# A sparse-attention decoder layer on eight cores: x loaded in chunk order, ScalarE copies the compressed results, three score banks and one filling bank

### Which function is being tuned?

```python
def hybrid_layer(x, ...):                       # x 4 x 2048 x 2048
    hn = rmsnorm(x, norm_g)
    (q, kc, vc, ks, vs, kw, vw, g_nsa, z_attn,
     u, c_c, c_b, z_conv, g_merge) = split(hn @ w_in + b_in)
    kcb = silu(blocks(kc + pe_k) @ w1_k) @ w2_k     # compressed keys, 127 blocks of 32 rows, step 16
    vcb = silu(blocks(vc + pe_v) @ w1_v) @ w2_v
    o_cmp, p_cmp = softmax_attention(q, kcb, vcb)   # 16 heads of 128, 4 groups of keys
    idx = top8(overlap(p_cmp), blocks of 64 rows)   # first, current and last block forced
    o_sel = softmax_attention(q, ks[idx], vs[idx])
    o_win = softmax_attention(q, kw, vw, window 512)
    gb = sigmoid(g_nsa)
    o_attn = gb[0] * o_cmp + gb[1] * o_sel + gb[2] * o_win
    y_attn = (o_attn * silu(z_attn)) @ p_attn
    y_conv = (c_b * (conv3(c_c * u) + conv_b) * silu(z_conv)) @ p_conv
    gm = sigmoid(g_merge)
    return rmsnorm(x + (gm[0] * y_attn + gm[1] * y_conv) @ w_o, final_g)
```

### Which lines change?

- The x tiles are loaded and worked in the order 0, 2, 4, 6, 1, 3, 5, 7, 8, 10, ..., and a chunk of kc or vc starts when its four tiles are through; the tiles from the fifth on wait for panels.
- The w2 matmuls follow after both w1 streams, with the branch gates (gn) between them; the gates go ahead of the first queries instead of behind the values, and the first group's values are woven around the first unit's compressed attention.
- ScalarE, not VectorE, copies c0 and c1 out of PSUM, with one copy each; VectorE's chain works on the copy in SBUF.
- The ring has three banks; the filling chunks have one (bank 7) instead of two, and leave the last of their steps free.
- The compressed attention of the next unit is issued later in a unit, its selection one item earlier in the longer ones.
- The last result (o of unit 31) and the waits at the end of the attention come after the first chunks of the z gate.

```diff
-FILL_BANKS = (2, 7)
+FILL_BANK = 7
...
-    def chunk(k, seg, rows, eng, bank=None):
+    x_banks, gate_banks, own_banks = (itertools.cycle(b) for b in ((0, 1, 2, 3), (4, 5, 6), (1, 2, 3, 4, 5, 6, 0, 7)))
+    value_banks, late_banks = itertools.cycle((3, 4, 5, 6)), itertools.cycle((FILL_BANK, 3, 4, 0, 1, 2, 5, 6))
+    fill_bank = itertools.repeat(FILL_BANK)
...
-        chunk(k, "vv", [(tt, g, 0, 256) for tt in range(16)], "dve", bank)
-
-    group(0)
-    chunk(panel([win("gn", 0, 48)], 0), "gn", [(2 * qt + 1, 0, 0, 48) for qt in range(8)], "dve")
+        chunk(k, "vv", [(tt, g, 0, 256) for tt in range(16)], "dve", value_bank)
+
+    chunk(panel([win("gn", 0, 48)], 0), "gn", [(2 * qt + 1, 0, 0, 48) for qt in range(8)], "dve", gate_banks)
+    group(0, own_banks, value_banks)
...
     for g in (1, 2, 3):
         lo = len(chunks)
-        group(g, FILL_BANKS)
+        group(g, fill_bank, fill_bank)
...
-        busy = max(1, hi - lo)
+        busy = max(1, hi - lo - 1)
...
-        oc = T("oc", [128, 1024], F32)
+        oc = T("oc", [128, 2, 4, 161], F32)
...
+        order = [8 * a + 2 * c + b for a in range(2) for b in range(2) for c in range(4)]
...
         def cmp_at(u, j):
-            return u < 31 and j == (0 if selects(u + 1) else n_items[u] - 4)
+            return u < 31 and j == ((0 if n_items[u] == 8 else 2) if selects(u + 1) else n_items[u] - 4)
 
         def cmp_values_at(u, j):
-            return u < 31 and j == (1 if selects(u + 1) else n_items[u] - 3)
+            return u < 31 and j == ((1 if n_items[u] == 8 else 4) if selects(u + 1) else n_items[u] - 3)
 
         def sel_at(u, j):
-            return u < 31 and selects(u + 1) and j == n_items[u] - 3
+            return u < 31 and selects(u + 1) and j == n_items[u] - (3 if n_items[u] < 13 else 4)
...
-        by_act = list(itertools.accumulate(key[0] not in ("c0", "c1") for key in ring))
-        sa_at = {key: by_act[n] for n, key in enumerate(ring)}
-
-        chain0 = [0] + list(itertools.accumulate(19 if selects(u) else 11 for u in range(32)))
+        sa_at = {key: n + 1 for n, key in enumerate(ring)}
+
+        chain0 = [0] + list(itertools.accumulate(15 if selects(u) else 7 for u in range(32)))
...
-            def compress(seg, src, wb, pe_off):
...
                         for hc in range(2):
-                            mm(psb[6][:, hc:hc + 1], w[:, il, hc * 128:(hc + 1) * 128],
+                            mm(psb[bank + 2][:, hc:hc + 1], w[:, il, hc * 128:(hc + 1) * 128],
                                peT[:, pe_off + i:pe_off + i + 1], i == 0 and hc == 0, i == 31)
-                            t = mm(psb[4 + hc][:, 0:508].rearrange("p (g n) -> p g n", g=4),
+                            t = mm(psb[bank + hc][:, 0:508].rearrange("p (g n) -> p g n", g=4),
                                    w[:, il, hc * 128:(hc + 1) * 128],
                                    src[:, i % 16, :, i // 16:i // 16 + 127], i == 0, i == 31)
                     t.then_inc(s_mm, 1)
-                n = 1 if wb else 0
+
+            def compressed_keys():
                 for hc in range(2):
-                    pe.wait_ge(s_hid, 2 * n + hc + 1)
-                    if seg == "w1k":
-                        t = mm(psb[0][:, 0:508].rearrange("p (g n) -> p g n", g=4), w2[:, wb + hc, :], hid[:, :, hc, :],
-                               hc == 0, hc == 1)
-                    else:
-                        for g in range(4):
-                            t = mm(psb[0][0:127, g * 128:(g + 1) * 128], hid[:, g, hc, :], w2[:, wb + hc, :],
-                                   hc == 0 and g == 0, hc == 1)
+                    pe.wait_ge(s_hid, hc + 1)
+                    t = mm(psb[0][:, 0:508].rearrange("p (g n) -> p g n", g=4), w2[:, hc, :], hid[:, :, hc, :],
+                           hc == 0, hc == 1)
                 t.then_inc(s_w2, 1)
-                pe.wait_ge(s_cb, n + 1)
+
+            def compressed_values():
+                for hc in range(2):
+                    pe.wait_ge(s_hid, 2 + hc + 1)
+                    for g in range(4):
+                        t = mm(psb[7][0:127, g * 128:(g + 1) * 128], hid[:, g, hc, :], w2[:, 2 + hc, :],
+                               hc == 0 and g == 0, hc == 1)
+                t.then_inc(s_w2, 1)
 
             pe.wait_ge(d_id, 16)
-            for tt in range(8):
+            for tt in range(4):
                 transposes(tt)
+            later = {1: (4, 5, 6, 7), 3: (8,), 5: (9,), 7: (10,), 9: (11,), 11: (12,), 12: (13,), 13: (14,), 15: (15,)}
             for n, i in enumerate(of_seg("kc", "vc")):
-                pe.wait_ge(s_hn, (14, 16, 30, 32)[chunks[i].ci])
+                pe.wait_ge(s_hn, 8 * chunks[i].ci + 8)
                 feature_chunk(i, all_cols)
-                if n < 16 and n % 2:
-                    transposes(8 + n // 2)
+                for tt in later.get(n, ()):
+                    transposes(tt)
             pe.wait_ge(d_pe, 16)
             pe.wait_ge(d_w2, 16)
-            compress("w1k", kcR, 0, 0)
-            compress("w1v", vcR, 2, 32)
-            before = [i for i in of_seg("q", "ks", "kw", "vv", "gn") if i < fills[0][0]]
-            for i in before:
-                seg = chunks[i].seg
-                if seg in ("vv", "gn"):
-                    token_chunk(i, position)
-                else:
-                    feature_chunk(i, own_cols if seg == "q" else all_cols)
+            pe.wait_ge(s_hn, 32)
+            compress("w1k", kcR, 4, 0)
+            compress("w1v", vcR, 1, 32)
+            compressed_keys()
+            for i in of_seg("gn"):
+                token_chunk(i, position)
+            compressed_values()
+            for n, i in enumerate([i for i in of_seg("q", "ks", "kw") if i < fills[0][0]]):
+                if n == 6:
+                    pe.wait_ge(s_cb, 2)
+                feature_chunk(i, own_cols if chunks[i].seg == "q" else all_cols)
 
...
             def ring_bank(key):
                 n = ring_no[key]
-                if n >= 2:
-                    k, v = ring[n - 2]
-                    if k in ("c0", "c1"):
-                        pe.wait_ge(s_cch, chain0[v] + (2 if k == "c0" else 4))
-                    else:
-                        pe.wait_ge(s_sa, sa_at[k, v])
-                return psb[n % 2]
+                if n >= 3:
+                    pe.wait_ge(s_sa, n - 2)
+                return psb[n % 3]
...
-            pe.wait_ge(s_ea, ea_at[before[-1]])
-            pe.wait_ge(s_ed, ed_at[before[-1]])
+            pe.wait_ge(s_ea, ea_at[index["kw", 0, 3]])
+            pe.wait_ge(s_ed, ed_at[index["gn", 15, 0]])
             pe.wait_ge(d_cB, 16)
             pe.wait_ge(s_halo, 1)
             cmp_scores(0)
-            cmp_values(0)
+            for tt in range(16):
+                if tt == 8:
+                    cmp_values(0)
+                token_chunk(index["vv", tt, 0], position)
             score(0)
             score(1)
+            pe.wait_ge(s_ed, ed_at[index["vv", 15, 0]])
             for it, (u, j) in enumerate(items):
...
-            results(31)
-            pe.wait_ge(s_sa, by_act[-1])
-            pe.wait_ge(s_fw, FN * 32)
-
-            for i in of_seg("za"):
+            for n, i in enumerate(of_seg("za")):
+                if n == 1:
+                    pe.wait_ge(s_fs, FN * 32)
+                if n == 2:
+                    results(31)
+                if n == 3:
+                    pe.wait_ge(s_sa, len(ring))
                 feature_chunk(i, own_cols)
...
             hidden("w1v", 1)
+            for i in of_seg("gn"):
+                act.wait_ge(s_ed, ed_at[i])
+                act.activation(out=gsig[:, chunks[i].tile // 2, :], in_=gtmp[:], func=AF.Sigmoid).then_inc(s_gs, 1)
             for i in of_seg("q", "ks", "kw"):
                 if i < fills[0][0]:
                     (queries if chunks[i].seg == "q" else keys)(i)
-            for i in of_seg("gn"):
-                act.wait_ge(s_ed, ed_at[i])
-                act.activation(out=gsig[:, chunks[i].tile // 2, :], in_=gtmp[:], func=AF.Sigmoid).then_inc(s_gs, 1)
+
+            def cmp_copy(u):
+                if u:
+                    act.wait_ge(s_cch, chain0[u])
+                if u >= 2:
+                    act.wait_ge(s_fw, FN * (u - 1))
+                for k, h0, hn in (("c0", 0, 3), ("c1", 3, 1)):
+                    n = ring_no[k, u]
+                    act.wait_ge(s_sc, n + 1)
+                    act.activation(out=oc[:, u % 2, h0:h0 + hn, :],
+                                   in_=psb[n % 3][:, 0:161 * hn].rearrange("p (h c) -> p h c", h=hn),
+                                   func=AF.Identity).then_inc(s_sa, 1)
...
             cmp_exp(0)
+            cmp_copy(0)
             item_exp(0)
...
+                if cmp_values_at(u, j):
+                    cmp_copy(u + 1)
...
             compressed("w1k", 0)
             compressed("w1v", 1)
+            compressed_out("w1k", 0)
...
-            for i in of_seg("vv"):
```

(81 more changed lines are left out.)

44 lines of the change are left out of this document (21 added, 23 removed).

### Where does the old version spend its time?

The page is one execution under the profiler, slowest core; times in us unless marked ns, Lnnn a source line. Parts: engine busy times, 40 slices in busy tenths (PEclk is TensorE's granted clock), DMA queues, the critical chain, the costliest instruction groups (busy, mean ns, idle before and its releaser), DMA issues.

```text
span 2056.2 us, 32402 instructions; the slowest of 8 cores (2046.1 to 2056.2 us)
## 1 busy us (share of the span) xinstructions
PE 1934.6 (94%) x12186; PEld 1092.2 (53%) x12186; DVE 585.0 (28%) x1612; ACT 550.8 (27%) x907; POOL 201.6 (10%) x235
## 2 busy tenths in 40 slices
PE   2999997999999999999899999999999999999998
PEld 2444463566457457556444555555544444444587
DVE  5310014334432522554211222333311111111225
ACT  4321114544554554544312111100011111110013
POOL 0101110000100000000111111111111111111200
PEclk9999998999999999999999999999999999999999
DMA  9837405211411221322395565566565566556974
GB/s 282 149 47 93 41 6 58 25 22 22 42 22 22 22 22 22 40 29 38 44 121 73 71 83 74 70 82 79 67 82 75 70 81 82 70 74 83 236 92 165
DMA packets 242103, 147.89 MB, mean 72 GB/s; under 512 B 39456, under 2 KB 236448, under 8 KB 238752
## 3 DMA queue, kind: packets, MB, share of 16 engines
q0 software_dynamic: 235760, 110.50, 44.1%
q1 hardware_dynamic: 6192, 35.31, 4.9%
HBM read 247.89 MB, written 8.39 MB: 125 GB/s over the span
## 4 chain that ended last, share of the span: by engine, by line
PE 92%; DMA 2%; issue 2%; DVE 2%; ACT 1%; another core or an unknown queue 1%; DVEq 0%; POOL 0%; SPq 0%; ACTq 0%; POOLq 0%
PE psum L361 92%; PE psum L372 1%; DMA sb_KV<-xctx 1%; DMA sb_pan<-w_in 1%; DMA sb_KV<-w_in 1%; DVE sb_impw L839 0%; ACT sb_selbT L684 0%; DVE sb_R L758 0%; ACT sb_pT L679 0%; DVE sb_hT L766 0%; DVE sb_oc L837 0%; ACT sb_ex L645 0%; ACT sb_R L600 0%; ACT sb_R L611 0%
## 5 line engine op out<-in xcount | busy, mean ns | idle before, releaser
L361 PE MATMUL psum<-sb_hT,sb_pan 128*128 128x512 bf16 (+2 forms) x4096 | 877.1, 364 | 18.7 <-DMA sb_pan<-w_in 16.4
L361 PEld LDWEIGHTS psum<-sb_hT,sb_pan 128*128 128x128 bf16 x4096 | 400.3, 98 | 438.5 <-issue 27.0
L361 PE MATMUL psum<-sb_hT,sb_KV 128*128 128x512 bf16 (+2 forms) x2048 | 406.0, 359 | 4.7 <-DMA sb_KV<-w_in 2.6
L361 PE MATMUL psum<-sb_R,sb_KV 128*128 128x512 bf16 (+1 forms) x1328 | 319.3, 349 | 44.2 <-DVE sb_impw L839 27.9
L361 PEld LDWEIGHTS psum<-sb_hT,sb_KV 128*128 128x128 bf16 x2048 | 199.9, 98 | 207.8 <-issue 5.6
L679 ACT ACTIVATE sb_pT<-psum 128x512 bf16<-128x512 f32 x392 | 233.6, 597 | 250.7 <-PE psum L361 249.4
L611 ACT ACTIVATE sb_KV<-psum,sb_cA 128x512 f32<-128x512 f32 (+2 forms) x144 | 92.6, 643 | 690.2 <-PE psum L361 690.2
L1026 POOL DMA_DIRECT2D sb_pan<-w_in x116 | 102.4, 893 | 1053.6 <-PE psum L361 1016.8
L361 PEld LDWEIGHTS psum<-sb_R,sb_KV 128*128 128x128 bf16 x1328 | 130.0, 98 | 123.7 <-issue 56.7
L361 PEld LDWEIGHTS psum<-sb_KV,sb_pT 128*128 128x128 bf16 x1728 | 133.6, 98 | 70.8 <-issue 3.5
L361 PE MATMUL psum<-sb_KV,sb_pT 128*128 128x129 bf16 x1728 | 169.3, 221 | 0.6 <-ACT sb_pT L679 0.3
(11 more groups left out here) (107 smaller groups left out, 1064.9 us busy)
## 6 DMA issues: line engine op xcount, KB each, us to landing
sb_pan<-w_in POOLq DMA_DIRECT2D x82, 512.0 KB, 7.5
sb_KV<-w_in POOLq DMA_DIRECT2D x54, 512.0 KB, 7.4
sb_R<-xctx SPq DMA_DIRECT2D x8, 1024.0 KB, 10.7
sb_KV<-xctx SPq DMA_DIRECT2D x8, 1024.0 KB, 10.5
sb_pan<-w_in POOLq DMA_DIRECT2D x32, 256.0 KB, 6.0
sb_pan<-p_conv POOLq DMA_DIRECT2D x16, 512.0 KB, 6.6
sb_KV<-p_attn POOLq DMA_DIRECT2D x16, 512.0 KB, 6.6
sb_hT<-xctx SPq DMA_DIRECT2D x8, 1024.0 KB, 13.4
```

The costliest lines, as they stand in the source:

```text
L361: return pe.matmul(out, lhsT=lhsT, rhs=rhs, start=start, stop=stop, skip_group_check=True)
```

### What were the times without the change?

| what | before |
|---|---|
| time, median of 3 runs | 2056.72 us (2056.45 to 2057.3) |
| the profiled execution | 2057.77 us, span of the slowest core 2056.2 us |
| TensorE busy | 1934.6 us, 94% of the span |
| VectorE, ScalarE, GpSimd busy | 585.0, 550.8, 201.6 us |
| TensorE busy in 0 to 50 us | 14.92 of 50 us |
| TensorE busy in 300 to 350 us | 35.74 of 50 us, granted clock 0.83 |
| TensorE busy in 400 to 500 us | 94.47 of 100 us |
| TensorE busy in 1000 to 1050 us | 43.27 of 50 us, granted clock 0.93 |
| TensorE busy in 1200 to 2000 us | 795.87 of 800 us |

### What was expected?

The prediction took TensorE to bound the kernel, so only closing its gaps pays. Its terms, -25 -10 +5 -5 -5 -4, gave -44 us; it kept 39 and forecast 2018 us, range 2004 to 2035.

### Faster or slower?

Faster: a run takes 0.94% less time than it did.

The kernel takes 2039.28 us, median of four runs (2036.18 to 2074.34), against 2057.01 us (2056.45 to 2059.68) of before; the ratio is 0.9906 with a 95% interval of 0.9887 to 0.9926. So it is faster by 0.9%, not by the 1.9% forecast, and lies 4 us above the forecast range.

A forecast was written before the change was run, and what follows sets the result against it.

The forecast's parts named there:

- the copies: Attention: with ScalarE copying and a third score bank, 25 of 27.9 us of TensorE's waits behind the compressed results' copy go.
- the selection's waits: Attention: selection copy issued one item earlier in units of 13 or more items; 10 of 14.7 us of waits go.
- the single filling bank: Attention: one filling bank instead of two lets a chunk wait for the eviction of the one before; plus 5 us.
- the start: First projections: two chunks start at about 35 us, the next at about 58; only some 5 us won.
- compression: Compression stage: hidden activations of two streams and the copies behind them overlap with other multiplications; minus 5 us.
- the panel: Wait of 12.92 us for the next query panel, sharing a slot with the branch gates: moves, does not vanish; 0.
- the 5 us kept back in the forecast: Whole kernel: of the summed gain of 44 us only 39 was kept, since hidden waits often uncover others.
- the end of the attention: Last normalization, 1.14 us, and the copies about it, hidden by the z gate's first chunks; minus 4 us.

### Why was the prediction right and wrong?

**The main cause of the outcome.** The kernel became faster because a third score bank (a PSUM bank of the ring that scores and compressed results share) took TensorE's waits for the copy of the compressed results out of its path. Group 1 of the attention, the second eight of its 32 units, took 171.7 us before, 165.1 with the change, 172.0 with two score banks and two filling banks and all else of the change, and 165.3 with three score banks and VectorE copying, in one copy each. The gain fell short of the forecast in two places: one filling bank (for the projections that TensorE works in between), together with VectorE's chain for the next unit issued later, made group 3, the last eight units, 8.1 us longer than before, and the new loading of x won nothing.

**Right: the copies.** The prediction gave back 25 of 27.9 us of waits behind the copy of the compressed results; 1.8 us were left, so 26.1 went. It credited ScalarE's copying together with the bank; the bank alone did it: with ScalarE copying and two score banks 21.8 us of these waits stayed. Of the selection's waits it took 10 of 14.7 us; 9.3 went, and with two score banks too. The earlier issue of the selection, to which it put them, was in every run and was not tested alone.

**Wrong in size, the largest miss: the single filling bank.** The prediction put 5 us on it, since a step is left free between chunks, and named VectorE's chain as what an eviction might stand behind. Measured were 14.0 us of waits for VectorE's evictions, 10.2 of them in the last group, and about 4.7 us more by the clock: in that group TensorE's granted clock was at its lower level (1.2 GHz) for 3.4 us after the wait of 3.16 us and for 6.0 us after the wait of 3.38 us. That makes some 19 us for a term of 5. With two filling and two score banks again group 3 fell from 178.1 to 169.5 us, although it then waited for score banks; with the chain issued as early as before and one bank it fell to 170.3 us, and 5.0 us of its waits stayed. So the one bank and the later chain share the loss. The prediction had not priced that issuing the chain later puts it right ahead of the normalization of the selected results, from 844.59 to 850.94 us in the case shown by the trace, 6.4 us in one piece with the eviction behind it. Queries and keys, evicted by ScalarE, did not suffer; values and convolution chunks, evicted by VectorE, did.

The sum closes with it. The four groups were to win 30 us (25 and 10, less 5) and won 11.1, if group 0 is credited with the 6.6 us of group 1 and the rest of its gain with the query panel. The start was to win 5 and lost 4.4 on the slowest core; compression and the panel won 6.5 instead of 5, the end 4.5 instead of 4. That is 26 us short, and the 5 us kept back in the forecast stand against it: the 21 us between 2018 and 2039. Of the 19 us missing in the groups 14 are the filling bank; the others lie in part in a new wait of 3.6 us for the normalization of the selected results.

**Wrong: the start.** The prediction read that two chunks could start at about 35 us and the next at about 58, a gain of 5 us. They started at 36.6 to 41.3 and at 60.0 to 65.3 on the eight cores, latest on the slowest one. There compression began 4.4 us later than before, on the mean of the eight 0.6 us later. The step that failed: the time at which a tile was through VectorE in the old order of loading, 34.67 us, was carried over to the new one. (34.67 us is also the fifth tile's time; the fourth was through at 30.94, the end of the first row below.) VectorE's program normalizes the next tile before it applies the gain to the present one, and the change holds exactly that next tile behind a panel. The trace of after shows the normalization of the fifth tile at 37.50 us and the gain of the fourth only at 38.70.

Before, the gain of the fourth tile:

```profile
28.59 2.35 DVE L766 TENSOR_TENSOR sb_hT<-psum,sb_cA 128x1024 bf16<-128x1024 bf16 x2
```

After, the normalization of the fifth and the gain of the fourth:

```profile
37.50 1.29 DVE L786 TENSOR_SCALAR sb_R<-sb_R,sb_stat 128x2048 bf16<-128x2048 f32 x1
38.70 2.35 DVE L795 TENSOR_TENSOR sb_hT<-psum,sb_cA 128x1024 bf16<-128x1024 bf16 x2
```

What delayed the first chunk delayed all: on every core the second pair came 22.6 to 24.3 us behind the first, and compression 113.7 to 114.6 us behind the second. With the gain put first at the fourth tile alone, the first chunk started at 29.8 us, the second pair still at 63.3, and the time did not change; with it put first at the eighth tile as well, the pair started at 53.9, compression began 5.8 us earlier on the mean, and the kernel took 2033.2 us. The Trainium skill, PSUM — Partial Sum Buffer, section "Engine vs sequencer instructions", says that the queues of ScalarE, VectorE and GpSimd are strictly first in, first out. The trace agrees, with that 38.70 behind 37.50.

The early chunks were also run at a bad price. On the slowest core they took 9.80 us for 32 multiplications, against 6.91 at full clock, behind a pause of 14.58 us; behind the second pause, of 4.02 us, the next pair took 9.73 us. That is 5.7 us for two such ramps; before, there was one, of 1.8 us (8.68 against 6.91). The granted clock from the first chunk to compression is 0.95 of full speed on average; it does not give the cost by itself, since TensorE stood still in part of the slow time. With x loaded as before, one pause and one ramp, compression began at 174.9 to 176.1 us on all cores. The Trainium skill, TensorE: Matmul & The Clock Gate, section "What's actually happening", names only two levels of the clock, 1.2 and 2.4 GHz. The traces here agree: every granted stretch is 0.5 or 1.0 of full speed, so 0.95 is a mixture in time.

**Right: compression, the panel and the end of the attention.** Compression was to win 5 us and the query panel's wait to move and not to go. The w1 stage became 7.6 us shorter, but the panel's wait moved from 305 us (12.92) to 219 us (10.31), so that the stage before the attention grew by 7.9 us and group 0 fell by 6.8 us more than group 1. The three stages together, less the 6.6 us that group 1 won, fell by 6.5 us; the runs do not separate compression from the panel. The end of the attention was put at 4 us and gave 4.5.

### What carries over to other kernels?

When a transfer is held back on purpose, look at what each in-order engine has queued ahead of the work that the earlier data could start: the order on VectorE, not the arrival of x, decided when the first projections ran. When a buffer is moved from one ring to another, price the ring that loses it by the longest run of work that the evicting engine can put ahead of one eviction, not by the eviction's own length. And test a bundle by its parts: here the third score bank carried the gain of the attention, the change of the copying engine did nothing, the filling bank and the later chain gave a good part of it back, and the loading of x won nothing.

### What was not expected of the hardware?

Few long waits can cost more than many short ones. Group 1 of before had 11.6 us of TensorE idle in waits of at most 0.9 us, and its granted clock stayed at 1.00; group 3 of after had 13.2 us idle with single waits of 3.16 and 3.38 us, and its clock fell to the lower level twice. These are the stretches of after behind the first of them, and at the second, where the first 0.8 us are still the wait (columns as in the stages above):

```profile
852.40:855.80 3.40, 2.88 (x13) 1.40 (x12) 0.00 (x0) 0.28 (x1) 0.00 (x0) 0.50 0.02 5
...
893.40:900.20 6.80, 5.97 (x21) 2.69 (x22) 0.68 (x1) 0.60 (x1) 0.00 (x0) 0.50 0.00 0
```

The same wait does not always do it. All eight cores have both waits, and 14 of the 16 were followed by a fall. On core 3 the wait of 3.38 us was not: the five multiplications behind it took 1.24 us instead of 2.29, and its group 3 took 175.4 us instead of 178.1.

```profile
892.05 1.24 PE L365 MATMUL psum<-sb_hT,sb_pan 128*128 128x512 bf16 x5 [3.38 <-DVE sb_KV L964]
```

The cores also drifted apart: before, the eight spans lay between 2046.1 and 2056.2 us, after between 2023.3 and 2038.4. Part of this is the start (compression begins within 5.6 us on the cores instead of 2.3), part the query panel's wait (8.0 to 13.6 us on the cores of after). What makes one core later than another was not isolated.
